# Two fused transformer blocks on one core: the pool mixer's sums of squares moved behind its last band product, and the routing's second low halves moved behind the selection

## The chip, the cores and the metric

The kernel runs on one core of a Trainium2 chip. The core has a tensor engine (PE: matmuls, and beside them weight loads, PEld), VectorE (DVE), ScalarE (ACT), GpSimd (POOL) and SyncE (SP), which issues nearly all DMAs. The engines run side by side and meet at semaphores. The metric is the device time of one launch in microseconds; lower is better.

## The reference

Two blocks over 256 tokens of width 1024, all in float32. The first puts 16 meta tokens ahead (272 rows, `T`), and has a pool mixer layer and an attention layer, each with a feed-forward network. The second has three mixers side by side and then a mixture of experts. The change touches the pool mixer and the router of the experts:

```python
def rms_norm(x, g):
    y = xf * lax.rsqrt(jnp.mean(xf * xf, axis=-1, keepdims=True) + EPS)
    return (y * g.astype(jnp.float32)).astype(x.dtype)
...
    # pool_mixer: trailing causal mean minus the token, per channel group
    outs.append((c - lag) / cnt - hg[:, :, gi])
    y = jnp.einsum('blgc,gcd->blgd', p, w_groups).reshape(B, L, D_MODEL)
...
    # first_block, layer 0
    hs = hs + rms_norm(mix, norm_mix_post[layer])
...
    # hierarchical_moe: 4 groups of 8 experts, the best two of the best group
    g_top = jnp.argmax(g_logits, axis=-1)
    e_val, e_loc = lax.top_k(e_in, TOP_K)
    e_w = jax.nn.softmax(e_val, axis=-1) * g_w[:, None]
    y = routed_experts(xt, e_idx, e_w, w_gate, w_up, w_down)
```

## The kernel before

The program is written by hand: each engine has one block of instructions in a fixed order, and waits on named semaphores (`wait_ge`). Nothing reorders them later, so an instruction that waits holds up all that stands behind it on its engine. Activations lie with the channels on the partitions, eight chunks of 128 channels (`KD`) by tokens. A float32 matmul whose operands aren't split runs in two passes, and the profile counts each. Most weights and activations are split into a high part and a low part (`_h`, `_l`): ACT copies the high part, DVE subtracts it from the whole for the low one.

**The pool mixer** (PE, from L1436). For each chunk `c` PE makes one band product of three matmuls (L1442 to L1444) into one of four PSUM banks. ACT squares the result (L780) and copies it to `mix` (L968). The norm behind it needs the sum of the squares over all channels. POOL adds the squares of chunks 0 to 3 into `sqsum` (L623, L627), and PE multiplies `sqsum` and then the squares of chunks 4 to 7 by a matrix of ones (`sum_squares`, L1372), five products that accumulate in bank 6. The first of them waits for POOL. ACT makes `rstd` of it (L786, L787), DVE scales and adds to the residual (L2021, L611), ACT makes the high part (`xhT`, L887), and the feed-forward network begins on PE (L1310).

**The routing.** After the norm, PE makes the router's logits (L1790) and transposes the normed tokens (L1795, four PSUM banks). ACT copies them as high parts (`h2h`, L1192) and DVE subtracts for the low parts (`h2l`, `tokens_low`, L2112): first halves (channels 0 to 511) for q = 0, 1 and second halves for q = 2, 3. DVE's `routing` (L2089) finds the two experts of each token, as one-hot rows. Meanwhile PE multiplies the projection of the per-layer inputs (`per_layer`, L1807), each product evacuated by ACT (L1198). The one-hot sum (L2138) releases five small products (L1814 to L1818) that count each token's rank within its expert; DVE reads them (L2148, L2151), makes a column number for each token, and from that the selection matrix `psel` (`select`, L2177 and L2180). POOL makes eight diagonal blocks of the columns and weights (L765).

PE opens four banks of the later sum with zeros (L1935), keeps its array busy with ten products that nobody reads (`stay_busy`, L1284), and gathers the selected tokens (L1826, L1827): the first gather takes the first halves, the second gather the second halves. Each is copied out half by ACT (L1207) and half by DVE (L2530) before the next may start. Then come the spread product of the diagonal blocks (L1945) and the loop over 16 teams of two experts (L1854, L1868, L1928), for which SP streams three transfers of 2048 KB per team through six slots.

Of the kernel before, what the change touches and what calls it, by code (L numbers as in the profile page):

```python
# [7 lines left out]
BF16 = mybir.dt.bfloat16  # L8
I32 = mybir.dt.int32
ACT = mybir.ActivationFunctionType  # L10
ALU = mybir.AluOpType
# [3 lines left out]
P = 128  # L15
D = 1024
KD = D // P
N_META = 16
SEQ = 256
T = N_META + SEQ  # L20
NB = SEQ // P
# [17 lines left out]
NE = 32  # L39
# [120 lines left out]
def bass_two_blocks(nc, a, out):  # L160
# [4 lines left out]
    with ctx:  # L165
        def sb(name, shape, dt=F32, within=None):
            return (within or ctx).enter_context(nc.sbuf_tensor(name, shape, dt))
# [3 lines left out]
        def sem(name):  # L171
            if name not in sems:
                sems[name] = ctx.enter_context(nc.semaphore(name))
            return sems[name]
# [32 lines left out]
        iota = sb("iota", [P, 2 * P])  # L207
# [36 lines left out]
        ps = ctx.enter_context(nc.psum_tensor("ps", [P, 8, 512], F32))  # L244
# [67 lines left out]
        zero = take(SEQ)  # L312
# [64 lines left out]
        def square_at(name, c):  # L377

            if name == "mixpost0":
                return gained[:, c, :]  # L380
            return mix[:, c, :] if name in ("mixpre0", "pre1", "norm1", "norm2", "ple") or name.startswith("ffnpre") else sq[:, (SQ0[name] + c) % 4, :]
# [231 lines left out]
        def sums(name, c):  # L613

            return SUMS0[name] + max(c, 1)
# [664 lines left out]
        def stay_busy(pe, bank, n, of=cst):  # L1280

            weights, moving = of[:, 0:P // 2].bitcast(BF16), of[:, 0:min(SEQ, of.shape[1])].bitcast(BF16)
            for _ in range(n):
                pe.matmul(ps[:, bank, 0:moving.shape[1]], weights, moving, start=True, stop=True)  # L1284
# [71 lines left out]
        def _(pe):  # L1356
            mm = pe.matmul

            def sum_squares(name, c, n, rows=P):

                k, last, summed = SQ0[name] + c, dict(NORMS)[name] - 1, SUMMED.get(name, 0)
                if c < summed - 1:
                    return
                first = c == max(summed - 1, 0)
                if first and NORM[name]:
                    pe.wait_ge(sem("r_ready"), NORM[name])
                if c < summed:
                    pe.wait_ge(sem("sq_summed"), sums(name, c))
                else:
                    pe.wait_ge(sem("sq_ready"), k + 1)  # L1370
                src = sqsum[:, 0:n] if c < summed else square_at(name, c)[0:rows, 0:n]
                mm(ps[:, 6, 0:n], ones[0:rows, :], src, start=first, stop=(c == last)).then_inc(sem("sq_used"), summed if c < summed else 1)  # L1372
# [61 lines left out]
            for c in range(KD):  # L1434
                g = c // 2
                if c % 4 == 0:  # L1436
                    pe.wait_ge(sem("u_ready"), 3 + c // 2)
                if c >= 4:
                    pe.wait_ge(sem("mix_ready"), c - 3)
                o, f = ps[:, POOL_BANK[c % 4], :], slice(c * P, c * P + P)  # L1440
                rows = slice(g * BLOCK, (g + 1) * BLOCK)
                mm(o[:, 0:REACH], by_tokens[:, 0, f], opening[:, g, :], start=True, stop=False, skip_group_check=True)  # L1442
                mm(o[:, P:2 * P], by_tokens[:, 1, f], within[:, g, :], start=False, stop=False, skip_group_check=True)
                mm(o[:, 2 * P:T], by_last[rows, c % 2 * P:c % 2 * P + P], within[rows, g, g * BLOCK + 16:(g + 1) * BLOCK],  # L1444
                   start=False, stop=True, skip_group_check=True).then_inc(sem("u_psum"), 1)
                if c >= 6:
                    sum_squares("mixpost0", c - 3, T)
            for c in range(KD - 3, KD):
                sum_squares("mixpost0", c, T)
            pe.wait_ge(sem("brow_ready"), 2)  # L1450
            ffn_pe(pe, mm3, sum_squares, 0, T)
# [335 lines left out]
            for k in range(KD):  # L1787
                pe.wait_ge(sem("xn_ready"), k + 1)
                for b in range(NB):
                    ins = mm(ps[:, 0, b * 36:(b + 1) * 36], mix[:, k, b * P:(b + 1) * P], rw[:, k, :],  # L1790
                             start=(k == 0 and b == 0), stop=(k == KD - 1), skip_group_check=True)
# [38 lines left out]
            def gather(n):  # L1830

                for half in range(2):
                    for i in range(2):
                        ins = pick(ps[:, 5 + half, i * 2 * P:(i + 1) * 2 * P], n % 2 * 4 + half * 2 + i, psel[n // 2 % 2])
                    ins.then_inc(sem("gathered"), 1)
# [86 lines left out]
            def add_rows(b, chunks=range(KD)):  # L1922
# [3 lines left out]
                for c in chunks:  # L1926
                    for y in (yh, yl):
                        mm(ps[:, c // 2, c % 2 * SEQ:(c % 2 + 1) * SEQ], y[:, c * P:(c + 1) * P], places[b % 2][:, :],  # L1928
                           start=False, stop=False, skip_group_check=True)

            pe.wait_ge(sem("h2h_ready"), 4)
            pe.wait_ge(sem("h2l_ready"), 4)
            pe.wait_ge(sem("diag_ready"), 1)
            for c in range(4):
                mm(ps[:, c, :], zero[:, 0:P // 2].bitcast(BF16), zero.bitcast(BF16), start=True, stop=False, skip_group_check=True)  # L1935
            pe.wait_ge(sem("pp_ready"), KD)
            stay_busy(pe, 7, 10)
            pe.wait_ge(sem("psel_ready"), 1)
            gather(0)
            for evacuated in ("xb_ready", "xb_ready_d"):  # L1940
                pe.wait_ge(sem(evacuated), 1)
            gather(1)
# [146 lines left out]
        def routing(dve, chain):  # L2089
# [12 lines left out]
            desc, count, above, many = (scr[:, 400 + NE * i:400 + NE * (i + 1)] for i in range(4))  # L2102
# [5 lines left out]
            def tokens_low(q):  # L2108

                dve.wait_ge(sem("h2h_ready"), q + 1)  # L2110
                part = slice(q // NB * 512, (q // NB + 1) * 512)
                dve.tensor_tensor(h2l[:, q % NB, part], ps[:, 1 + q, :], h2h[:, q % NB, part].bitcast(F32), ALU.subtract)\  # L2112
                   .then_inc(sem("h2l_ready"), 1)

            for q in range(NB):
                tokens_low(q)
            dve.wait_ge(sem("router_psum"), 1)
            chain(dve.tensor_tensor(rl, ps[:, 0, 0:NB * width].rearrange("p (b n) -> p b n", b=NB),
                                    R("router_b", width).unsqueeze(1).to_broadcast([P, NB, width]), ALU.add))
# [8 lines left out]
            chain(dve.tensor_scalar(key44, oh4x, 3e38, -3e38, ALU.mult, ALU.add))  # L2128
            chain(dve.tensor_tensor(el4, rl[:, :, NGRP:].rearrange("p b (g e) -> p b g e", e=EPG), oh4x, ALU.mult))
            chain(dve.tensor_tensor(el, el, key, ALU.add))  # L2130
            dve.wait_ge(sem("filled"), 5)
            chain(dve.tensor_scalar(desc, iota[:, 0:NE], -1.0, float(NE), ALU.mult, ALU.add))
            chain(dve.tensor_reduce(v1, el, AX.X, ALU.max))
            first_of_ties(dve, chain, el, v1, desc, key, onehot(0))
            chain(dve.scalar_tensor_tensor(el, onehot(0), -3e38, el, ALU.mult, ALU.add))
# [5 lines left out]
            for i in range(2):  # L2141
                chain(dve.tensor_tensor(key, onehot(i), ranks[:, 0:NE].unsqueeze(1).to_broadcast([P, NB, NE]), ALU.mult))
                chain(dve.tensor_reduce(base[:, 2 * i:2 * i + 2], key, AX.X, ALU.add))
            for q in range(NB, 2 * NB):
                tokens_low(q)

            dve.wait_ge(sem("rank_psum"), 1)
            dve.tensor_reduce(many[:, 0:1], ps[:, 5, 2 * NE:3 * NE], AX.X, ALU.max)  # L2148
            before = ps[:, 5, 0:NB * NE].rearrange("p (b e) -> p b e", b=NB)
# [18 lines left out]
            dve.tensor_copy(small[:, 176:177], ranks[:, NE + ROUNDS - 1:NE + ROUNDS])  # L2168
            chain(dve.tensor_scalar(small[:, 177:178], ranks[:, NE + ROUNDS - 1:NE + ROUNDS], float(TEAMS * P), None, ALU.add))
            chain(dve.tensor_scalar(small[:, 172:176], small[:, 168:172], float(-TEAMS * P), None, ALU.add))  # L2170
            dve.wait_ge(sem("psel_ready"), 1)
            dve.wait_ge(sem("route_ready"), 1)

# [18 lines left out]
        def _(dve):  # L2192
# [330 lines left out]

            norm_input("norm2")
            routing(dve, chain)

            def gathered(n):
# [236 lines left out]
```

## Time and profile before

| | |
|---|---|
| median of 3 runs | 979.21 us (979.09 to 980.17) |
| the profiled execution | 978.97 us, its span 977.0 us |
| PE busy | 953.0 us, 98% of the span |
| PE weight loads busy | 796.0 us, 81% |
| DVE busy | 516.2 us, 53% |
| ACT busy | 417.9 us, 43% |
| POOL busy | 178.4 us, 18% |
| DMA | 211.77 MB, mean 217 GB/s |

All times of the trace are microseconds from the span's start; L12 is line 12 of the kernel before. A busy engine is one with an instruction under way, not one at its peak. A matmul's row includes the time until its result has left the array, so rows of consecutive matmuls overlap, and the next step starts ahead of the end of the one before. In a merged row the time runs from the start of the first to the end of the last.

### The profile page before, as it was taken

Reading aid. Unit: us, or ns where it says so; the run is one execution under the profiler, and the core shown is the slowest. Engines: PE = TensorE matmul, PEld = TensorE weight load, DVE = VectorE, ACT = ScalarE, POOL = GpSimd, SP = SyncE. Lnnn points to the kernel's source line nnn. Section 1 sums busy time; section 2 is a strip of 40 time slices with the busy share of each in tenths; the row PEclk is TensorE's granted clock in tenths of the full one; section 3 lists DMA queues with packets and bytes.
Section 4 is the critical chain, followed back from the end, with each engine's and each line's share of the span. In section 5 each row is a group of like instructions: output and inputs, shape, how many; then the busy total and the mean of one; then the engine's idle time right before and its main releaser. Section 6 shows DMA issues by size and latency. Waiting matters only on the chain.

```text
span 977.0 us, 16894 instructions
## 1 busy us (share of the span) xinstructions
PE 953.0 (98%) x6930; PEld 796.0 (81%) x6937; DVE 516.2 (53%) x919; ACT 417.9 (43%) x702; POOL 178.4 (18%) x238
## 2 busy tenths in 40 slices
PE   8999999999999999999999999989999999999996
PEld 6899999998988899999998999868754554554475
DVE  4555554436895645555347547874723333233266
ACT  5633333436686643334446546664311211211173
POOL 4143333121002243333121413101200000000010
PEclk9999999999999999999999999999999999999998
DMA  8344453457813344444564432118589999999921
GB/s 328 162 173 172 172 188 118 178 169 218 176 76 110 150 173 172 172 155 163 183 232 173 173 107 78 49 50 338 233 338 411 423 421 422 420 421 420 423 88 44
DMA packets 37069, 211.77 MB, mean 217 GB/s; under 512 B 2560, under 2 KB 16144, under 8 KB 18064
## 3 DMA queue, kind: packets, MB, share of 16 engines
q1 hardware_dynamic: 36432, 210.39, 56.6%
q8 instruction: 44, 0.72, 0.3%
q10 hardware_dynamic: 576, 0.52, 0.2%
q14 instruction: 17, 0.14, 0.0%
HBM read 209.83 MB, written 1.07 MB: 216 GB/s over the span
## 4 chain that ended last, share of the span: by engine, by line
PE 90%; ACT 4%; DVE 2%; issue 1%; POOL 1%; DMA 1%; SPq 0%; DVEq 0%; POOLq 0%; ACTq 0%
PE ps L1380 50%; PE ps L1854 11%; PE ps L1868 6%; PE ps L1928 3%; PE ps L1372 2%; PE ps L1826 2%; PE ps L1310 2%; PE ps L1827 2%; POOL sqsum L627 1%; PE ps L1532 1%; PE ps L1598 1%; PE ps L1464 1%; PE ps L1318 1%; PE ps L1807 1%; DMA ring<-in_w_pool 1%
## 5 line engine op out<-in xcount | busy, mean ns | idle before, releaser
L678 DVE TENSOR_TENSOR wl<-ring,wh 128x2048 fp32r<-128x2048 f32 (+3 forms) x103 | 204.5, 1987 | 170.9 <-ACT wh L797 170.8
L797 ACT ACTIVATE wh<-ring 128x2048 fp32r<-128x2048 f32 (+3 forms) x103 | 171.2, 1665 | 249.3 <-PE ps L1380 246.5
L1380 PE MATMUL ps<-xh,wh 128*128 128x256 f32 (+3 forms) x591 | 167.7, 284 | 0.8 <-DVE xl L2489 0.8
L1380 PE MATMUL ps<-xl,wh 128*128 128x256 f32 (+3 forms) x591 | 166.2, 281 | 0.0
L1380 PE MATMUL ps<-xh,wl 128*128 128x256 f32 (+3 forms) x591 | 166.2, 281 | 0.0
L1380 PEld LDWEIGHTS ps<-xh,wh 128*128 128x128 f32 (+3 forms) x591 | 109.1, 185 | 2.2 <-issue 1.3
L1380 PEld LDWEIGHTS ps<-xh,wl 128*128 128x128 f32 (+3 forms) x591 | 109.2, 185 | 0.1
L1380 PEld LDWEIGHTS ps<-xl,wh 128*128 128x128 f32 (+3 forms) x591 | 109.2, 185 | 0.0
L1380 PE MATMUL ps<-acth,wh 128*128 128x272 f32 (+1 forms) x352 | 100.2, 285 | 0.0
L1380 PE MATMUL ps<-acth,wl 128*128 128x272 f32 (+1 forms) x352 | 100.0, 284 | 0.0
L1380 PE MATMUL ps<-actl,wh 128*128 128x272 f32 (+1 forms) x352 | 99.8, 284 | 0.0
L1380 PE MATMUL ps<-xhT,wh 128*128 128x272 f32 x320 | 92.2, 288 | 0.0
L1380 PE MATMUL ps<-xhT,wl 128*128 128x272 f32 x320 | 92.2, 288 | 0.0
L1380 PE MATMUL ps<-xlT,wh 128*128 128x272 f32 x320 | 92.1, 288 | 0.0
L636 POOL TENSOR_TENSOR mix<-mix 128x272 f32<-128x272 f32 (+1 forms) x44 | 36.8, 835 | 184.9 <-DVE mix L2049 143.9
L1380 PEld LDWEIGHTS ps<-acth,wh 128*128 128x128 f32 x352 | 66.3, 188 | 0.0
L1380 PEld LDWEIGHTS ps<-acth,wl 128*128 128x128 f32 x352 | 66.2, 188 | 0.0
L1380 PEld LDWEIGHTS ps<-actl,wh 128*128 128x128 f32 x352 | 66.1, 188 | 0.0
L2581 DVE TENSOR_TENSOR yl<-ps,yh 128x512 fp32r<-128x512 f32 x32 | 20.6, 685 | 84.4 <-ACT yh L1243 84.4
L1380 PEld LDWEIGHTS ps<-xhT,wl 128*128 128x128 f32 x320 | 60.2, 188 | 0.0
L1380 PEld LDWEIGHTS ps<-xhT,wh 128*128 128x128 f32 x320 | 60.1, 188 | 0.0
L1380 PEld LDWEIGHTS ps<-xlT,wh 128*128 128x128 f32 x320 | 60.1, 188 | 0.0
(451 smaller groups left out, 1852.1 us busy)
## 6 DMA issues: line engine op xcount, KB each, us to landing
wring<-in_w_eg SPq DMA_DIRECT2D x32, 2048.0 KB, 13.2
ring<-in_w_gu SPq DMA_DIRECT2D x22, 2048.0 KB, 7.5
wring<-in_w_ed SPq DMA_DIRECT2D x16, 2048.0 KB, 11.7
ring<-in_w_dn SPq DMA_DIRECT2D x16, 1408.0 KB, 6.1
ring<-in_w_z SPq DMA_DIRECT2D x7, 2048.0 KB, 7.5
ring<-in_w_out SPq DMA_DIRECT2D x4, 1152.0 KB, 5.1
ring<-in_w_q SPq DMA_DIRECT2D x8, 512.0 KB, 6.2
ring<-in_w_o SPq DMA_DIRECT2D x8, 512.0 KB, 16.9
```

The costliest lines, as they stand in the source:

```text
L636: pool.tensor_tensor(mix[:, 6 + j, 0:n], mix[:, 2 + j, 0:n], mix[:, 4 + j, 0:n], ALU.mult)\
L678: ins = dve.tensor_tensor(to, src, h.bitcast(F32), ALU.subtract)
L797: ins = act.activation(to, src, ACT.Copy)
L1310: pe.matmul(ps[:, 2 * j + g, 0:n], w[:, k * 256 + g * P:k * 256 + g * P + P], xa[:, k, 0:n], start=(k == 0 and part == 0), stop=False)
L1372: mm(ps[:, 6, 0:n], ones[0:rows, :], src, start=first, stop=(c == last)).then_inc(sem("sq_used"), summed if c < summed else 1)
L1380: ins = mm(o, p, q, start=first and n == 0, stop=last and n == 2)
L1826: mm(out, h2h[:, k, at], select[:, k, :], start=(k == 0), stop=False)
L1827: ins = mm(out, h2l[:, k, at], select[:, k, :], start=False, stop=(k == NB - 1))
L1854: ins = mm(ps[rows, 4, :], x[:, k, rows], chunk(slot)[:, j, i * 512:(i + 1) * 512], start=(k == 0), stop=(k == KD - 1))
L1868: ins = mm(ps[rows, 6 + i, :], heT[:, k, rows], chunk(slot)[:, j, k * D + i * 512:k * D + (i + 1) * 512], start=(k == 0), stop=(k == 1))
L1928: mm(ps[:, c // 2, c % 2 * SEQ:(c % 2 + 1) * SEQ], y[:, c * P:(c + 1) * P], places[b % 2][:, :], start=False, stop=False, skip_group_check ...
L2581: dve.tensor_tensor(yl[:, i * 512:(i + 1) * 512], ps[:, 6 + i, :], yh[:, i * 512:(i + 1) * 512].bitcast(F32), ALU.subtract).then_inc(sem(" ...
```

## The change

It has two parts. In the pool mixer, PE's first two products of the sums of squares, which stood behind band products 6 and 7, now stand behind band product 7 with the other three. In the routing, DVE splits the second low halves behind the selection and the rest of its tail in place of ahead of the reading of the ranks, and makes the row of descending numbers (`desc`) ahead of the router's logits in place of in the middle of the selection. PE waits for the first halves only before the first gather, opens three banks and makes seven filling products ahead of it, and opens the fourth bank, with a wait for all four low halves, between the first and the second gather. That bank is one of those that the second halves are read from.

```diff
@@ tensor engine, pool mixer
                    start=False, stop=True, skip_group_check=True).then_inc(sem("u_psum"), 1)
-                if c >= 6:
-                    sum_squares("mixpost0", c - 3, T)
-            for c in range(KD - 3, KD):
+            for c in range(KD):
                 sum_squares("mixpost0", c, T)
@@ tensor engine, ahead of the gathers
+            def opened(c):
+                mm(ps[:, c, :], zero[:, 0:P // 2].bitcast(BF16), zero.bitcast(BF16), start=True, stop=False, skip_group_check=True)
+
             pe.wait_ge(sem("h2h_ready"), 4)
-            pe.wait_ge(sem("h2l_ready"), 4)
+            pe.wait_ge(sem("h2l_ready"), NB)
             pe.wait_ge(sem("diag_ready"), 1)
-            for c in range(4):
-                mm(ps[:, c, :], zero[:, 0:P // 2].bitcast(BF16), zero.bitcast(BF16), start=True, stop=False, skip_group_check=True)
+            for c in range(3):
+                opened(c)
             pe.wait_ge(sem("pp_ready"), KD)
-            stay_busy(pe, 7, 10)
+            stay_busy(pe, 7, 7)
             pe.wait_ge(sem("psel_ready"), 1)
             gather(0)
+            pe.wait_ge(sem("h2l_ready"), 2 * NB)
+            opened(3)
             for evacuated in ("xb_ready", "xb_ready_d"):
@@ DVE, routing
             for q in range(NB):
                 tokens_low(q)
+            dve.wait_ge(sem("filled"), 5)
+            chain(dve.tensor_scalar(desc, iota[:, 0:NE], -1.0, float(NE), ALU.mult, ALU.add))
             dve.wait_ge(sem("router_psum"), 1)
...
-            dve.wait_ge(sem("filled"), 5)
-            chain(dve.tensor_scalar(desc, iota[:, 0:NE], -1.0, float(NE), ALU.mult, ALU.add))
             chain(dve.tensor_reduce(v1, el, AX.X, ALU.max))
...
-            for q in range(NB, 2 * NB):
-                tokens_low(q)
-
             dve.wait_ge(sem("rank_psum"), 1)
...
             chain(dve.tensor_scalar(small[:, 172:176], small[:, 168:172], float(-TEAMS * P), None, ALU.add))
+            for q in range(NB, 2 * NB):
+                tokens_low(q)
             dve.wait_ge(sem("psel_ready"), 1)
```

On PE at the end of the pool mixer, `sqsum` being POOL's sum of the first four squares and `work` the band product's operands and then the other squares, there stands before:

```order
L1444 MATMUL ps<-work 128x16
L1372 MATMUL ps<-sqsum,ones 128x272
L1442 MATMUL ps<-work 128x143
L1443 MATMUL ps<-work 128x128
L1444 MATMUL ps<-work 128x16
L1372 MATMUL ps<-work,ones 128x272 x4
```

and after:

```order
L1444 MATMUL ps<-work 128x16
L1442 MATMUL ps<-work 128x143
L1443 MATMUL ps<-work 128x128
L1444 MATMUL ps<-work 128x16
L1372 MATMUL ps<-sqsum,ones 128x272
L1372 MATMUL ps<-work,ones 128x272 x4
```

The last band product (three rows) has moved ahead of the product that waits for POOL.

On DVE in the routing, from the expert bases (L2143) to the start of the ranks (L2148 and on), there stands before:

```order
L2143 TENSOR_REDUCE small<-work 128x2 [waits dve_chain]
L2112 TENSOR_TENSOR h2l<-ps,h2h 128x512 [waits h2h_ready,dve_chain]
L2112 TENSOR_TENSOR h2l<-ps,h2h 128x512 [waits h2h_ready]
L2148 TENSOR_REDUCE work<-ps 128x1 [waits rank_psum]
L2151 TENSOR_TENSOR work<-small,ps 128x64
```

and after, from the end of the tail (L2168 to L2170) to the copy of the first gather (`xb_even`, L2532):

```order
L2168 COPY small<-ranks 128x1
L2169 TENSOR_SCALAR small<-ranks 128x1
L2170 TENSOR_SCALAR small<-small 128x4 [waits dve_chain]
L2115 TENSOR_TENSOR h2l<-ps,h2h 128x512 [waits h2h_ready,dve_chain]
L2115 TENSOR_TENSOR h2l<-ps,h2h 128x512 [waits h2h_ready]
L2532 COPY xb_even<-ps 128x512 [waits gathered,route_ready,psel_ready]
```

The two low halves (L2112, after L2115) have moved from ahead of the ranks to ahead of that copy.

On PE ahead of the first gather, there stands before:

```order
L1935 MATMUL ps<-work 128x512 [waits diag_ready,h2l_ready,h2h_ready]
L1935 MATMUL ps<-work 128x512 x3
L1284 MATMUL ps<-cst 128x512 [waits pp_ready]
L1284 MATMUL ps<-cst 128x512 x9
L1826 MATMUL ps<-psel,h2h 128x256 [waits psel_ready]
```

and after, there and (behind the "...") between the two gathers:

```order
L1930 MATMUL ps<-work 128x512 [waits diag_ready,h2l_ready,h2h_ready]
L1930 MATMUL ps<-work 128x512 x2
L1284 MATMUL ps<-cst 128x512 [waits pp_ready]
L1284 MATMUL ps<-cst 128x512 x6
L1824 MATMUL ps<-psel,h2h 128x256 [waits psel_ready]
...
L1930 MATMUL ps<-work 128x512 [waits h2l_ready]
L1824 MATMUL ps<-psel,h2h 128x256 [waits xb_ready_d,xb_ready]
```

One opening has moved behind the first gather, and three fillers are gone.

## Rows read from the trace of the kernel before

**Rows 1.** The page's chain of work that ended last, by engine (shares of the span)

```profile
PE 90%; ACT 4%; DVE 2%; issue 1%; POOL 1%; DMA 1%; SPq 0%; DVEq 0%; POOLq 0%; ACTq 0%
```

**Rows 2.** Timeline of PE, mixer: start, us, engine, line, op, tiles, count [idle <-releaser]

```profile
25.70 0.39 PE L1444 MATMUL ps<-work 32*128 32x16 f32 x2
27.36 0.70 PE L1372 MATMUL ps<-sqsum,ones 128*128 128x272 f32 x2 [1.27 <-POOL sqsum L627]
27.89 0.41 PE L1442 MATMUL ps<-work 128*128 128x143 f32 x2
...
28.77 2.10 PE L1372 MATMUL ps<-work,ones 128*128 128x272 f32 x8
```

**Rows 3.** The chain in order of time, from the mixer on: start us, us, what

```profile
26.48 0.75 POOL sqsum L627
...
49.35 186.82 PE ps L1380 x1488
```

**Rows 4.** Timeline, DVE, routing, from the router products to the first gather's copy

```profile
689.11 0.23 DVE L2118 TENSOR_TENSOR work<-ps,row 128x72 f32<-128x72 f32 x1 [0.41 <-PE ps L1790]
...
691.20 0.18 DVE L2132 TENSOR_SCALAR work<-iota 128x32 f32<-128x32 f32 x1
...
694.24 0.22 DVE L2138 TENSOR_TENSOR small<-small 128x64 f32<-128x64 f32 x1
...
695.22 0.22 DVE L2143 TENSOR_REDUCE small<-work 128x2 f32<-128x64 f32 x1
695.47 1.29 DVE L2112 TENSOR_TENSOR h2l<-ps,h2h 128x512 fp32r<-128x512 f32 x2
696.68 0.18 DVE L2148 TENSOR_REDUCE work<-ps 128x1 f32<-128x32 f32 x1
...
699.23 0.88 DVE L2180 SCALAR_TENSOR_TENSOR psel<-iota,small,psel 128x256 fp32r<-128x256 f32 x2
...
701.33 0.28 DVE L2170 TENSOR_SCALAR small<-small 128x4 f32<-128x4 f32 x1
702.69 0.69 DVE L2530 COPY xb_even<-ps 128x512 f32<-128x512 f32 x1 [1.08 <-PE ps L1827]
```

**Rows 5.** Timeline, PE, routing, from the projection products to the spread product

```profile
693.91 0.59 PE L1807 MATMUL ps<-work 128*128 128x256 f32 x2
694.52 0.41 PE L1814 MATMUL ps<-small,cst 128*128 128x32 f32 x2
...
695.44 0.39 PE L1818 MATMUL ps<-small,ones 128*128 128x32 f32 x2
...
698.33 2.32 PE L1284 MATMUL ps<-cst 128*128 128x512 bf16 x10
...
703.53 0.36 PE L1826 MATMUL ps<-psel,h2h 128*128 128x256 f32 x1 [0.97 <-DVE xb_even L2530]
...
705.51 1.98 PE L1945 MATMUL ps<-work,ones 128*128 128x512 f32 x4
```

**Rows 6.** Timeline, POOL and DVE, the diagonal blocks, and the first feed-forward network

```profile
700.36 5.09 POOL L765 TENSOR_SCALAR work<-cst,small 128x128 f32<-128x128 f32 x8 [19.42 <-DVE small L2160]
...
49.74 0.43 DVE L2049 TENSOR_TENSOR mix<-ps,rstd 128x272 f32<-128x272 f32 x1
...
51.33 2.29 DVE L678 TENSOR_TENSOR wl<-ring,wh 128x2048 fp32r<-128x2048 f32 x1 [1.16 <-ACT wh L797]
...
49.99 0.78 POOL L642 TENSOR_TENSOR actl<-mix,acth 128x272 f32 x1 [0.18 <-POOL acth L639]
...
51.69 2.56 POOL L636 TENSOR_TENSOR mix<-mix 128x272 f32<-128x272 f32 x1 [0.93 <-ACT mix L895]
```

**Rows 7.** Windows (us, busy by engine, PEclk, DMA share, GB/s) and the longest PE pause

```profile
8.54 3.72 PE L1397 MATMUL ps<-ring,work 128*128 128x256 f32 x16 [2.08 <-DMA ring<-in_w_pool]
...
8.00:16.00 8.00, 7.46 (x72) 6.08 (x73) 3.53 (x9) 2.05 (x7) 1.88 (x3) 1.00 1.02 426
722.00:760.00 38.00, 38.00 (x215) 19.74 (x212) 13.63 (x35) 6.40 (x14) 0.00 (x0) 1.00 1.00 408
```
## The prediction

> **What bounds the kernel now.** The page comes first: the tensor engine (PE) carries 90% of the chain that ended last [rows 1]. So the change can only pay where PE waits for something, or does what it need not. It touches two such places, and behind each the chain view shows PE work without a gap: 186.82 us of one line from 49.35 on [rows 3], and the expert loop, in which PE is busy for 38.00 of 38.00 us [rows 7]. A start that is moved there moves the end by as much, unless something between has its own clock. The DMA is the candidate, since it too is at a share of 1.00 in the expert loop. But a transfer is issued only when PE frees its slot, and PE, busy throughout, never waits for one there [rows 7]: the DMA is near its limit but not late, and it moves with PE.
>
> Place one, the pool mixer. POOL's third addition starts at 26.48 and takes 0.75, so the sum of chunks 0 to 3 is there at 27.23 [rows 3]. PE has finished band product 6 by 26.09, stands idle for 1.27 us, and multiplies that sum at 27.36; only then comes band product 7 (27.89 to 28.77) and behind it the last four sums, 2.10 us to 30.87 [rows 2]. Product 7 needs nothing that is late. It stands behind a wait that isn't its own.
>
> Place two, the routing. VectorE (DVE) ends its last step ahead of the ranks at 695.44, then splits two low halves for 1.29 us and reads the ranks at 696.68 [rows 4], though the rank products ended at 695.83 [rows 5]. From there the chain is serial: the selection matrix is ready at 700.11 (699.23 + 0.88), the tail ends at 701.61, and DVE waits 1.08 us for the first gather, which it copies at 702.69 [rows 4]. PE hasn't waited for the selection: ten filling products from 698.33 keep the array until 700.49 (ten at 0.216, from (2.32 - 0.38) / 9). Then it does wait, 0.97 us, for DVE's copy ahead of the second gather at 703.53 [rows 5].
>
> **Part 1, the mixer.** No instruction is added or taken out; product 7 moves ahead of the wait. It starts at about 26.1 and costs as much as now, 0.88 us (27.89 to 28.77), so it ends by 27.1, inside the idle 1.27 us. What it waits for by itself, the copy of chunk 3 out of its bank, is an early one, and nothing in the 0.53 from the sum's start to the product's (27.36 to 27.89) shows a wait. The sum at 27.36 still waits for POOL, whose work is the same. Then five sums follow without a break. One after a pause takes 0.70, four take 2.10, so each further one (2.10 - 0.70) / 3 = 0.47, and five end at 27.36 + 0.70 + 4 x 0.47 = 29.93 in place of 30.87 [rows 2]: **0.94 us**. Bounds: 0.88 (the product's bare stretch) and 1.00 (with the longer first step of the four behind a product). The fifth sum needs ScalarE's square of chunk 7, which comes as soon as product 7 is out; it has the four sums ahead, 2 us, for it. What is late next is the same serial chain as now, rstd, DVE, ScalarE, PE, 0.94 earlier.
>
> **Part 2, DVE in the routing.** The row of descending numbers (0.18, its place in the chain 0.21, from 691.20 to 691.41) moves into a gap: ahead of 689.11 DVE waits 0.41 us for the router products [rows 4]. I cost it at nothing there; without that gap it would cost its 0.21 again. The one-hot sum, now at 694.24 to 694.46, comes 0.21 earlier. PE can use 0.18 of that, since the projection products ahead leave the array at 694.34 (the last step starts at 694.13, one step is 0.216) and the rank product starts at 694.52 [rows 5]. So the ranks end at 695.65. DVE is free at 695.23, with the low halves gone from that place, and reads the ranks at about 695.72 (0.06 for the hand-over, as from 694.46 to 694.52). That is 0.96 earlier than 696.68, not the full 1.29 + 0.21: **the wait for the rank products takes the place of the low halves.** The selection is then ready at 699.15.
>
> **Part 3, PE.** One of four openings and three of ten fillers go from ahead of the first gather: 4 x 0.216 = 0.86, with the 0.18 of the ranks 1.04. The array is free at 699.45 and the selection is there, so the first gather begins 0.96 to 1.04 earlier. Without the shorter fill it would have been the fill that set it: 0.3 or so of the selection's gain would have gone. The fourth opening and its wait for all low halves now stand between the gathers, in the wait for DVE's copy.
>
> **Part 4, the low halves' new place.** DVE's tail ends at 701.61 - 0.96 = 700.65, the two splits take 1.21 to 1.29, and the copy of the first gather, queued behind them, starts at 701.92, while that gather's data could be taken from 701.7 on (702.69, where DVE waited for it, less 0.96 to 1.04). So the copy comes **0.77 us** earlier, and DVE, not PE, sets it. What follows (the second gather, the spread product, the first expert product) moves by 0.77 if POOL is in time. POOL's eight diagonal blocks (5.09 from 700.36 to 705.45) end just as PE wants them at 705.51 [rows 5, 6]. They start behind the selection, so 0.96 earlier, and have 0.2 us more room than now.
>
> The blocks now run beside the splits, and a POOL instruction can be held up by DVE. Beside L678, a split of weights (2.29 from 51.33) both of whose inputs lie in SBUF, L636 took 2.56. Beside L2049, which as the low halves reads PSUM and one SBUF tile, L642, of the same shape, took 0.78 [rows 6]. I take no delay. The Trainium skill (SBUF — State Buffer, Who interferes with whom) has the same two cases, and adds that whoever comes second blocks fully. By that, the two additions of the next selection (two SBUF inputs) could hold the last diagonal block for as long as they take; by the 0.88 of the pair [rows 4] that would be an end of POOL at about 705.1 (an estimate), and part 4 would be worth 0.4 in place of 0.77. The trace has the two side by side already, and the 5.09 contains what they cost there.
>
> **Sum.** 0.94 + 0.77 = 1.71 us. Against the profiled execution, 978.97 (span 977.0 and 1.97 around it): 977.26. That execution lies 0.24 below the median of the runs, 979.21, by which I forecast **977.5**, or 0.17% less. About 0.2%, 1.96 us, is what a measurement of this kernel can tell from no change, so the likeliest result is just inside.
>
> **Rivals.**
> - The routing gives nothing back. If the splits or the diagonal blocks are slowed by each other, the first copy or the spread product comes as late as now. For it: both ends are tight (0.2 us of room). Against it: [rows 6]. Time 979.21 - 0.94 = 978.3.
> - PE sets the second gather after all: the splits overlap the tail, the copy starts when the first gather ends, 0.96 earlier, and the mixer gives its upper 1.00. Time 977.2.
> - The change in the mixer doesn't do what it says: something else holds the first feed-forward products, such as the weights' second tile, and 0.94 is lost ahead of 49.35. Against it: from 49.35 on PE runs for 186.82 us without a gap, so the weights come in time there [rows 3]. Time 978.4.
> - The other side: the granted clock falls from 2.4 to 1.2 GHz because fewer fillers bridge the wait between the gathers. The second gather (1.98, 703.53 to 705.51) and the spread product (1.98) would take twice as long: 979.21 - 1.71 + 3.96 = 981.5. It decides from a pause longer than any that the trace shows at full clock. That is 2.1 us, ahead of L1397, with the clock at 1.00 in the stretch behind it [rows 7]; the pause here will be 1.1 or so. The Trainium skill (TensorE: Matmul & The Clock Gate, Part 1) says that the throttled state is the default and activity releases it; the stretches of [rows 7] show the full one.
>
> **How the numbers follow.** The forecast 0.55 (its own range 977.0 to 978.0), routing lost 0.14, PE sets it 0.19, mixer lost 0.06, slower 0.06. Below 977.25 lie nearly all of the second rival and a third of the forecast's own range: faster 0.35. Slower 0.06, the rest, 0.59, within 0.2%. The range, 976.8 to 978.5, takes in all but the last rival and the outer ends.
>
> **What would show it.** In the trace of after: band product 7 at about 26.1 and the sums from 27.36 to 29.9 without a break; the rank read at 0.96 less than now plus the 0.94 of the mixer (about 694.8); the selection, the first gather, the copy at 0.96, 1.0 and 0.77 earlier still; the two splits between the tail and that copy, with no DVE idle of 1.08 left; POOL's blocks done before the second gather. I am wrong if the sums start later than 27.4, if DVE's copy waits for PE, if the spread product waits for POOL, or if a stretch behind 49 or 707 has grown.

## The result, and the profile after

| | before | after |
|---|---|---|
| median, 15 runs each on one chip | 979.09 us (977.31 to 981.72) | 976.72 us (974.55 to 979.00) |
| the profiled execution, its span | 978.97, 977.0 | 976.23, 974.5 |

The changed kernel is faster: the ratio is 0.9973, interval 0.9964 to 0.9981, so 1.9 to 3.5 us are gone. The forecast was 977.5, the range 976.8 to 978.5; the measured 976.72 lies just below it.

The chain that ended last is shared by the engines as before [rows 1]:

```profile
PE 90%; ACT 4%; DVE 3%; issue 1%; POOL 1%; DMA 1%; SPq 0%; DVEq 0%; POOLq 0%; ACTq 0%
```

The mixer in the timeline of after (start, us, engine, line, tiles, [idle <-releaser]; lines behind the mixer have other numbers than before, by up to 5):

```profile
26.07 0.39 PE L1444 MATMUL ps<-work 32*128 32x16 f32 x2
26.69 0.70 PE L1372 MATMUL ps<-sqsum,ones 128*128 128x272 f32 x2 [0.22 <-POOL sqsum L627]
27.22 2.00 PE L1372 MATMUL ps<-work,ones 128*128 128x272 f32 x8
...
29.26 0.40 ACT L786 ACTIVATE rstd<-ps 128x272 f32<-128x272 f32 x1 [1.71 <-PE ps L1372]
```

and rstd in that of before:

```profile
30.91 0.40 ACT L786 ACTIVATE rstd<-ps 128x272 f32<-128x272 f32 x1 [1.16 <-PE ps L1372]
```

The row at 26.07 is now the end of band product 7. The pause of 1.27 us [rows 2] has become 0.22, and the five sums follow each other without a break. From the first sum to rstd it is 29.26 - 26.69 = 2.57 us; before it was 30.91 - 27.36 = 3.55. That is 0.98 less.

The routing, in the same timeline, PE, DVE and POOL together:

```profile
682.42 0.63 PE L1788 MATMUL ps<-rw,mix 128*128 128x36 f32 x4 [0.58 <-DVE mix L2024]
...
686.92 0.17 DVE L2121 TENSOR_SCALAR work<-iota 128x32 f32<-128x32 f32 x1
687.48 0.23 DVE L2123 TENSOR_TENSOR work<-ps,row 128x72 f32<-128x72 f32 x1 [0.39 <-PE ps L1788]
...
694.10 0.19 DVE L2148 TENSOR_REDUCE work<-ps 128x1 f32<-128x32 f32 x1 [0.49 <-PE ps L1816]
...
696.66 0.88 DVE L2182 SCALAR_TENSOR_TENSOR psel<-iota,small,psel 128x256 fp32r<-128x256 f32 x2
...
697.61 0.47 PE L1824 MATMUL ps<-psel,h2h 128*128 128x256 f32 x1
...
697.79 5.10 POOL L765 TENSOR_SCALAR work<-cst,small 128x128 f32<-128x128 f32 x8 [18.57 <-DVE small L2160]
...
699.08 1.29 DVE L2115 TENSOR_TENSOR h2l<-ps,h2h 128x512 fp32r<-128x512 f32 x2
700.28 0.68 DVE L2532 COPY xb_even<-ps 128x512 f32<-128x512 f32 x1
...
700.42 0.39 PE L1930 MATMUL ps<-work 128*128 128x512 bf16 x1 [0.56 <-DVE h2l L2115]
701.11 0.36 PE L1824 MATMUL ps<-psel,h2h 128*128 128x256 f32 x1 [0.30 <-DVE xb_even L2532]
...
701.93 1.00 DVE L2182 SCALAR_TENSOR_TENSOR psel<-iota,small,psel 128x256 fp32r<-128x256 f32 x2
...
703.09 1.88 PE L1948 MATMUL ps<-work,ones 128*128 128x512 f32 x4
...
704.90 1.51 PE L1852 MATMUL ps<-wring,xb_even 128*64 128x512 f32 x6
```

To be read against [rows 4, 5] and three more rows of the timeline of before,

```profile
684.12 0.64 PE L1790 MATMUL ps<-rw,mix 128*128 128x36 f32 x4 [0.58 <-DVE mix L2021]
...
700.30 0.47 PE L1826 MATMUL ps<-psel,h2h 128*128 128x256 f32 x1
...
707.42 1.08 PE L1854 MATMUL ps<-wring,xb_even 128*64 128x512 f32 x4
```

each counted from the first router product (684.12 before, 682.42 after): the read of the ranks at 11.68 for 12.56, and it now waits 0.49 for PE; the last two selection instructions at 14.24 for 15.11; the first gather at 15.19 for 16.18; DVE's copy at 17.86 for 18.57, with no idle time ahead of it; the second gather at 18.69 for 19.41; the first expert product at 22.48 for 23.30. So 0.82 us are gone at the end.

Behind the mixer nothing has changed. The long line runs for the same 186.82 us [rows 3], 1.62 earlier, in the chain of after:

```profile
26.69 2.54 PE ps L1372 x10
...
47.73 186.82 PE ps L1380 x1488
```

The clock in the wait between the gathers is the full one, and the expert loop is as full as in [rows 7] (windows of after: us, busy by engine, PEclk, DMA share, GB/s):

```profile
697.00:707.00 10.00, 9.14 (x52) 5.72 (x52) 7.66 (x25) 2.91 (x5) 5.10 (x8) 1.00 0.00 1
720.00:760.00 40.00, 40.00 (x230) 21.38 (x228) 13.30 (x34) 6.28 (x13) 0.00 (x0) 1.00 1.00 411
```

The two spans differ by 2.52 us, and the marks split that: 0.67 ahead of the sums, 0.98 in them, 0.05 from rstd to the router, 0.82 in the routing. The 0.67 isn't the change's: the first pool product began at 7.70 in place of 8.54, when its weights had landed, and 0.67 of these 0.84 were left at the first sum. So by the trace the change is worth 1.80 us, and the timed runs say 2.4. Either that is chance, or something is missing.

### The profile page after: what moved, and what is told of

Same layout as the page of the kernel before. It is cut to its first block, busy times and chain, and to the rows that moved or that the text cites. A ratio compares the mean times of both kernels' runs of the same rounds, so it can differ in the third digit from the quotient of the medians.

```text
span 974.5 us, 16888 instructions
## 1 busy us (share of the span) xinstructions
PE 953.2 (98%) x6927; PEld 796.2 (82%) x6934; DVE 515.5 (53%) x919; ACT 418.1 (43%) x702; POOL 180.2 (18%) x238
## 4 chain that ended last, share of the span: by engine, by line
PE 90%; ACT 4%; DVE 3%; issue 1%; POOL 1%; DMA 1%; SPq 0%; DVEq 0%; POOLq 0%; ACTq 0%
PE ps L1380 50%; PE ps L1852 11%; PE ps L1866 6%; PE ps L1926 3%; PE ps L1372 2%; PE ps L1824 2%; PE ps L1310 2%; PE ps L1825 1%; POOL sqsum L627 1%; PE ps L1530 1%; PE ps L1596 1%; PE ps L1318 1%; PE ps L1462 1%; PE ps L1504 1%; PE ps L1997 1%
```

## The experiments

**The theories.** A: the change gives the 1.80 of the trace, and the rest is chance. B: the early start belongs to the change. A third: the parts help each other. The first four kernels led to C: in many executions of the kernel before, PE's pause in the mixer costs the full clock as well, and the shorter pause spares that.

Two numbers of every run are used below: its time, and the mean of the granted clock over the execution. Of the thirteen profiles (before, after, and one of each kernel below) it was 0.997 or more in the six whose windows of 2 us from 8 to 34 us are all at 1.00, and 0.996 or less in the seven in which some of these are lower. So in these the mean tells whether an execution lost its full clock early on, though not where.

**The kernel before, once more (e0_null), and the changed one (e1_again).** No edit.

> The kernel before, unchanged, timed against itself. It shows what the comparison can tell apart, and how far the start of the program (the first pool product, which waits for its weights: 8.54 us before, 7.70 after) moves from one execution to the next. Theory A (the change gives 1.8 us, 0.98 in the mixer and 0.82 in the routing, and the other 0.7 us between the two profiled executions is the arrival of the first weights, which is luck): the first pool product starts somewhere from 7.5 to 8.7 here too, though nothing is changed, and the ratio may lie 0.0005 off 1. Theory B (the start is part of the change): it starts at 8.5 as before, within 0.1, and the ratio is 1 within 0.0003.

> The changed kernel once more. Theory A: from POOL's sum to rstd 2.57 us (3.55 before) and from the router's first product to the first expert product 22.48 (23.30 before), as in the first profile; the ratio at 0.9982, 1.8 us; the first pool product somewhere from 7.5 to 8.7. Theory B: the ratio at 0.9974, 2.5 us, and the first pool product at 7.7.

Measured: 1.0010 (0.9998 to 1.0021) and 0.9969 (0.9959 to 0.9979). In e1_again the first pool product began at 7.39, the mixer's stretch was 2.57 and the routing's 22.47. In e0_null, the unchanged kernel, it began at 6.97, earlier than in any of the others: the start varies without the change, and theory B falls. But the program ended no earlier, at 977.28 for 977.03. Where the early start went stands in its timeline:

```profile
26.09 0.98 PE L1372 MATMUL ps<-sqsum,ones 128*128 128x272 f32 x2 [1.20 <-POOL sqsum L627]
26.86 0.68 PE L1442 MATMUL ps<-work 128*128 128x143 f32 x2
...
28.44 2.75 PE L1372 MATMUL ps<-work,ones 128*128 128x272 f32 x8
```

These are the rows of [rows 2] once more, 0.98 for 0.70 and 2.75 for 2.10. The windows say why, first those of e0_null, then those of the kernel before as profiled first (PEclk is the third number from the end):

```profile
24.00:26.00 2.00, 0.89 (x6) 0.67 (x6) 0.00 (x0) 2.00 (x6) 1.66 (x3) 1.00 1.05 451
26.00:28.00 2.00, 1.91 (x7) 1.54 (x7) 0.00 (x0) 0.20 (x1) 0.00 (x0) 0.59 0.94 401
28.00:30.00 2.00, 2.00 (x6) 1.69 (x7) 0.00 (x0) 0.87 (x2) 0.00 (x0) 0.56 1.02 434
30.00:32.00 2.00, 1.95 (x10) 1.22 (x10) 0.00 (x0) 0.75 (x2) 0.00 (x0) 1.00 1.01 434
```

```profile
26.00:28.00 2.00, 0.73 (x4) 0.59 (x4) 0.00 (x0) 1.42 (x4) 1.07 (x2) 1.00 1.01 434
28.00:30.00 2.00, 2.00 (x12) 1.68 (x11) 0.00 (x0) 0.87 (x2) 0.00 (x0) 1.00 1.00 426
```

It is the same program and the same pause, 1.20 and 1.27 us. In one execution the clock behind it fell to about its half, 1.2 GHz, for most of 4 us, in the other it stayed at 2.4. From the first sum to rstd e0_null took 31.22 - 26.09 = 5.13 us in place of 3.55: the fall cost 1.58 there.

**Each part alone (e2_mixer, e3_routing).** The first is the kernel before with the hunk of the change in the pool mixer alone, the second with all the others alone.

> The kernel before with the mixer's part of the change alone. Theory A: from POOL's sum to rstd 2.57 us in place of 3.55, the routing's stretch 23.30 as before, 0.98 us in all, ratio 0.9990. Theory B: 1.6 to 1.7 us, ratio 0.9983, with the first pool product at 7.7.

> The kernel before with the routing's part of the change alone. Both theories: from the router's first product to the first expert product 22.48 us in place of 23.30, 0.82 us, ratio 0.9992. A third theory, that the two parts help each other (an earlier start changes how later transfers meet), has this run and the one with the mixer alone add up to clearly less than the whole change of the same chip.

Measured: the mixer alone 0.9981 (0.9970 to 0.9992), or 1.9 us (0.8 to 2.9); the routing alone 0.9994 (0.9983 to 1.0005), or 0.6. In the traces each part does what it does in the whole: 2.60 from the first sum to rstd and 23.30 in the routing for the first, 3.55 and 22.48 for the second. The two make 2.5, the whole measured 3.0 (2.1 to 4.0) on the same chip: nothing shows that they help each other. The routing's interval holds its 0.82. The mixer's middle is twice its 0.98, but its interval holds 0.98 too.

**The pause filled, the order kept (e4_filler, e9_filler_again).**

```diff
 # kernel before, PE, behind band product 6
+                if c == 6:
+                    stay_busy(pe, 3, 5)
                 if c >= 6:
                     sum_squares("mixpost0", c - 3, T)
```

> The kernel before, in its old order, with one thing added: five filling products (0.216 us each, 1.08 in sum) on PE in the pause of 1.27 us ahead of the sum of chunks 0 to 3. Nothing else waits for them, so the work that follows the pause starts when it did. Theory A (the two moves give 1.80 us and the rest of the measured difference is luck) and theory B (the start belongs to the change): the time is that of the kernel before, a ratio of 1.000, and the mean granted clock of its runs is spread as that kernel's (0.997 or more in 5 of 46 timed runs so far). Theory C (in the pause PE loses its full clock in many executions of the kernel before, for 1.58 us more in the profile of its repetition, and the change shortens the pause to 0.22 us): the sums still end 3.55 us ahead of rstd, without a fall of the clock behind the pause; the mean granted clock is 0.997 or more in about two thirds of the runs, as in the changed kernel (18 of 26); and the time is 0.7 to 1.1 us less than before, a ratio of about 0.999.

> The kernel before with the five filling products in the mixer's pause once more, since the interval of its first timing (0.9982 to 1.0004) holds both theories. Theory C: 0.9991 (0.85 us less), and a mean granted clock of 0.997 or more in about two thirds of the runs. Theory A: 1.000.

The timeline of e4_filler: five products that nobody reads lie where PE stood still, and all the rest is as long as in [rows 2].

```profile
25.90 0.39 PE L1444 MATMUL ps<-work 32*128 32x16 f32 x2
26.23 1.25 PE L1284 MATMUL ps<-cst 128*128 128x512 bf16 x5
27.53 0.70 PE L1372 MATMUL ps<-sqsum,ones 128*128 128x272 f32 x2
...
28.94 2.10 PE L1372 MATMUL ps<-work,ones 128*128 128x272 f32 x8
```

Measured: 0.9993 (0.9982 to 1.0004) and 0.9990 (0.9980 to 1.0000). No useful work moved, the first sum to rstd is 3.55 as ever, and yet the mean clock is 0.997 or more in 14 of 24 runs. In the kernel before it is so in 17 of the 110 runs beside these experiments. The interval of each timing by itself still takes in no change, and e0_null, in which nothing was changed, lay 0.9 us off. By the means of the runs the two are 0.7 and 1.1 us below the kernel before, and taken together 0.9 (0.3 to 1.5). In the clock each of the two stands apart: 7 of 12 runs for 8 of 35, and 7 of 12 for 4 of 29.

**Filled, with the routing's part (e7_filler_routing).** The same five products in e3_routing.

> The routing part of the change alone, and the same five filling products in the mixer's pause, with the order of the mixer as before. Theories A and B: the time of the routing part alone, 0.82 us less than before by its trace, a ratio of 0.9992. Theory C: 0.82 and 0.7 to 1.1 more for the clock kept up, 1.5 to 1.9 us less than before, a ratio of 0.9980 to 0.9985, and a mean granted clock of 0.997 or more in about two thirds of the runs (the routing part alone: 2 of 12).

Measured: 0.9981 (0.9971 to 0.9992), 1.9 us, and 0.997 or more in 8 of 12 runs, where the routing alone, on another chip, had 2 of 12. Both as theory C wanted.

**The pause put back, in the new order (e8_pause), beside the changed kernel (e10_after_again).**

```diff
 # changed kernel, PE, behind band product 7
+            pe.wait_ge(sem("mix_ready"), KD)
             for c in range(KD):
                 sum_squares("mixpost0", c, T)
```

> The changed kernel with the pause put back into the mixer while the new order stays: ahead of the first sum PE waits until ScalarE has copied chunk 7 too (in the changed kernel's profile that copy ends at 27.54, and band product 7 at 26.46), so it stands idle for some 1.1 us behind band product 7, about as long as the kernel before does behind band product 6 (1.27). By the trace alone (theory A) this costs 0.9 us: the first sum starts 0.9 later, at about 1.15 behind the end of product 7, the sums take 2.57 to rstd as in the changed kernel, and the routing keeps its 0.82. Theory C adds: the mean granted clock is 0.997 or more in few of the runs (15 of 93 in the two kernels that have the pause so far, 56 of 86 in those that have it filled or shortened), which costs 0.8 us more on average, so 1.7 us more than the changed kernel in sum, a ratio of about 0.999 to the kernel before. Without theory C the clock is spread as in the changed kernel, and the ratio is 0.998.

> The changed kernel once more, beside the two others on one chip. Theory C: 2.6 us less than before (1.80 by the trace and 0.85 by the clock), a ratio of 0.9973, of which the filling products alone give a third. Theory A: 1.80 us less, 0.9982.

The timeline and the windows of e8_pause:

```profile
26.48 0.39 PE L1444 MATMUL ps<-work 32*128 32x16 f32 x2
28.07 1.25 PE L1372 MATMUL ps<-sqsum,ones 128*128 128x272 f32 x2 [1.20 <-ACT mix L968]
29.11 3.18 PE L1372 MATMUL ps<-work,ones 128*128 128x272 f32 x8
```

```profile
26.00:28.00 2.00, 0.87 (x6) 0.65 (x6) 0.00 (x0) 1.97 (x6) 0.83 (x2) 1.00 1.03 442
28.00:30.00 2.00, 1.93 (x4) 1.51 (x5) 0.00 (x0) 0.00 (x0) 0.00 (x0) 0.52 1.07 459
30.00:32.00 2.00, 2.00 (x7) 1.55 (x6) 0.00 (x0) 0.00 (x0) 0.00 (x0) 0.63 0.95 410
32.00:34.00 2.00, 2.00 (x10) 0.69 (x7) 0.75 (x2) 0.83 (x2) 0.00 (x0) 1.00 0.92 393
```

A pause of 1.20 us, made by another engine in another order, and the clock falls behind it: the sums take 4.25 to rstd in place of 2.57. Measured: 0.9987 (0.9978 to 0.9996) for e8_pause, 0.9973 (0.9963 to 0.9982) for the changed kernel on the same chip. So the pause costs 1.5 us by the means of the two (978.59 - 977.09; 0.8 to 2.2), where the trace without a fall has 0.9; without an effect on the clock 0.998 was expected, with it 0.999. The interval holds both, and the clock's share, 4 of 11 runs at 0.997 or more against 9 of 12, is less extreme than the "few" of the expectation. By itself this run doesn't decide between the theories. The changed kernel does against theory A: A's 0.9982 lies above the intervals of the first timing and of e1_again (up to 0.9981 and 0.9979), and at the end of this one.

**Two further moves (e5_further).**

```diff
 # changed kernel, PE: sums 4 and 5 ahead of the one that needs POOL
-            for c in range(KD):
-                sum_squares("mixpost0", c, T)
+            for c in (4, 5, 3, 6, 7):
+                sum_squares("mixpost0", c, T, ends=(4, 7))
 # DVE, routing: one of the two low halves ahead of the read of the ranks
+            tokens_low(NB)
             dve.wait_ge(sem("rank_psum"), 1)
...
-            for q in range(NB, 2 * NB):
-                tokens_low(q)
+            tokens_low(NB + 1)
```

> The changed kernel with two more moves of the same kind. In the mixer, the two sums that need nothing of POOL (chunks 4 and 5) go ahead of the sum of chunks 0 to 3, so that PE no longer waits the 0.22 us for POOL behind band product 7. In the routing, one of the two low halves goes back ahead of DVE's read of the ranks, into the 0.49 us that DVE now waits there for the rank product. By all theories: the mixer's stretch 0.2 us shorter than the changed kernel's; the read of the ranks 0.1 to 0.2 later, the copy of the first gather about 0.4 earlier by DVE's own work (0.65 less ahead of it), unless the first gather's data then come last: with it 2.1 us from its first product, that is 0.3 earlier at most. Together 0.4 to 0.6 us less than the changed kernel in the trace, and a ratio of about 0.9965 to 0.997 to the kernel before. Theory C adds only that the clock stays up as often as in the changed kernel.

Measured: 0.9976 (0.9963 to 0.9988), no better than the changed kernel. The mixer's half worked: from the start of the last band step to rstd 2.91 us (27.48 to 30.39) in place of 3.19. The routing's half gave nothing, 22.52 in place of 22.48, by this timeline:

```profile
697.83 5.04 POOL L765 TENSOR_SCALAR work<-cst,small 128x128 f32<-128x128 f32 x8 [18.71 <-DVE small L2163]
...
699.93 0.69 DVE L2534 COPY xb_even<-ps 128x512 f32<-128x512 f32 x1
...
700.77 0.36 PE L1826 MATMUL ps<-psel,h2h 128*128 128x256 f32 x1 [0.53 <-DVE xb_even L2534]
...
702.92 1.99 PE L1950 MATMUL ps<-work,ones 128*128 128x512 f32 x4
```

and by the first weight load of its spread product:

```profile
702.92 0.30 PEld L1950 LDWEIGHTS ps<-work,ones 128*128 128x128 f32 x2 [0.21 <-POOL work L765]
```

From the first router product, at 682.31, the copy comes at 17.62 and the second gather at 18.46, each 0.23 or 0.24 earlier than in the changed kernel. But the spread product stands at 20.61 for 20.67: POOL's diagonal blocks end at 697.83 + 5.04 = 702.87, and it had to wait for them. They start behind the selection, which came 0.14 later for the low half ahead of it (the blocks at 697.83 - 682.31 = 15.52 for 15.37). My expectation had left POOL out.

**More filling at the start (e6_start).** `stay_busy(pe, 7, 40, ones)` in place of 32, ahead of the first weights.

> The changed kernel with 40 in place of 32 filling products at the very start, where PE waits for the first weights (0.11 us each at full clock, up to 0.9 more). The granted clock fell in the pool products in two of the six profiles so far (1.0 and 1.7 us of wait ahead of them), but not in the kernel before's profile (2.1 us of wait). Theory C: if that wait is what loses the clock there, the mean granted clock is 0.997 or more in nearly all runs, and the time is 0 to 0.5 us less than the changed kernel's, less what the fillers cost where the weights come early (they end at about 8.0, the first pool product started between 6.97 and 8.81). If that wait has no part in it, the clock is spread as in the changed kernel, and the time is the same or up to 0.5 us longer. Theory B (the start matters by itself): the first pool product never starts earlier than 7.9, and the time is 0.3 or so longer.

Measured: 0.9978 (0.9969 to 0.9987), with 10 of 12 runs at 0.997 or more, for 27 of 38 of the changed kernel. That is in the direction of a spared fall in the pool products, but the difference is too small to call, and the time isn't shorter. No version beat the changed kernel.

**All runs together.** Executions of 0.997 or more, by what lies in the mixer's pause:

| pause of 1.1 to 1.3 us, if the pool products kept their clock | runs | no pause, a filled one, or 0.25 at most | runs |
|---|---|---|---|
| kernel before | 17 of 110 | changed kernel, three timings | 27 of 38 |
| routing alone | 2 of 12 | mixer alone | 7 of 12 |
| pause put back | 4 of 11 | filler, twice; filler and routing | 14 of 24; 8 of 12 |
| | | two further moves; more filling | 6 of 12; 10 of 12 |
| sum | 23 of 133 | sum | 72 of 110 |

Split by that mean clock, the kernel before takes 977.94 us on average at 0.997 or more and 979.42 below; the changed kernel 976.08 and 977.88. So among runs with the clock kept the change gives 1.86 us (the trace: 1.80), among the others 1.54, and a lost clock costs 1.48 or 1.80 (the trace of e0_null: 1.58). The means of all runs are 979.20 and 976.60, 2.60 apart. Weighted by the changed kernel's runs, 27 x 1.86 and 11 x 1.54 in 38 make 1.77; and the share of executions with a lower mean went from 93 of 110 to 11 of 38, 0.556 less, which at 1.48 makes 0.82. Together 2.59. That the two make up the 2.60 shows nothing, since they split the same runs; what could have come out otherwise is the 1.86 for the trace's 1.80 and the 1.48 for its 1.58.

The split hides one thing. The clock fell behind the mixer's pause in two of the seven profiles with a lower mean (e0_null, e8_pause), and in the pool products, ahead of all that the change touches, in the other five. One of these, e3_routing, has the mixer of the kernel before (windows at 0.80, 0.50 and 0.85 from 14 to 20 us), and its pause was nearly gone:

```profile
27.17 0.70 PE L1372 MATMUL ps<-sqsum,ones 128*128 128x272 f32 x2 [0.22 <-POOL sqsum L627]
```

PE came late there, and POOL was almost done; the clock didn't fall a second time. So in such an execution the new order has little left to save: from the first pool product to rstd e3_routing took 23.00 us and e10_after_again, with a fall at the same place, 22.74. The falls in the pool products are in the counts of both columns. Without e6_start, whose start differs, the right column has 36 low runs of 98, 0.37, and the kernel before 0.85; so some 0.48 of its runs may be put down to the pause. With 0.98 for the order where the pool products kept their clock, the mixer's part comes to 0.63 x 0.98 + 0.37 x 0.26 + 0.48 x 1.58 = 1.5 us. This is an estimate from a few profiles; e2_mixer measured 1.9 (0.8 to 2.9).

## Why the prediction was right or wrong

**What bounds the kernel: right.** A start that is moved moves the end. From rstd to the router it is 653.16 for 653.21 us, and from the first expert product to ACT's first copy of the last sum (L1243, at 935.45 and 937.96) 230.55 for 230.54.

**Part 1, the mixer: the term was mis-sized.** Its order went as foretold: band product 7 directly behind 6, the first sum still behind POOL, five sums without a break, 0.98 us less in the trace for a forecast of 0.94 (0.88 to 1.00). The step that failed is the pricing of the pause by the rows of one execution. In that one the clock stayed at 1.00, ahead of the mixer [rows 7] and behind its pause (the windows above), so the pause seemed to cost its own length only. In most executions of the kernel before an early fall of the clock is there, and the one that follows this pause costs 1.58 more. The part alone measured 1.9 us (0.8 to 2.9). By the shares above, the spared falls are worth some 0.8 us, and the fillers, which spare them without moving any work, gave 0.9. The sum against the median then carried the error on: a median of runs most of which had lost the clock was put beside a profile that hadn't.

I did weigh the clock, but as a loss between the gathers, and with the sentence that it "decides from a pause longer than any that the trace shows at full clock", 2.1 us. That was the wrong inference: that a pause was once survived at full clock doesn't show that it always is. Behind 1.20 us the clock fell in e0_null and in e8_pause. The Trainium skill (TensorE: Matmul & The Clock Gate, Part 1) says that the throttled state is the default and that activity releases it. On the release the trace agrees, with 0.59 and 0.56 behind the pause of e0_null and 1.00 again from 30 us on, after PE had worked without a gap.

**Part 2, DVE: right, a little too large.** The descending numbers lie in the gap at 686.92, and the gap of 0.39 is still there behind them. The low halves gone, DVE waits 0.49 for the rank products. The read of the ranks gained 0.88 and the selection 0.87, for 0.96.

**Part 3, PE: right.** The first gather came 0.99 earlier (0.96 to 1.04).

**Part 4, the copy: right in kind, 0.06 too large.** It came 0.71 earlier for 0.77, set by DVE's two splits and with no idle time ahead of it. The second gather moved by 0.72, and the first expert product by 0.82. The last 0.10 came behind the second gather, where the spread product took 1.88 for 1.98. Why is open.

POOL was in time: its blocks took 5.10 for 5.09 beside the splits, and ended at 702.89, 0.20 ahead of the spread product, as the sum had it. The sign that was to show it, "done before the second gather", was put too strictly: the second gather began at 701.11, and the blocks ended within it, as they did before. The price by the Trainium skill (SBUF — State Buffer, Who interferes with whom), 0.4 in place of 0.77, didn't come. That page has the full blocking among DVE's two-port modes; of an instruction with two SBUF inputs it says that it contends with a POOL instruction that reads SBUF, and the prediction carried the one over to the other. The view of the blocks' line (count: shortest, median, longest in ns, first and last start) shows what there is of it:

```profile
L765 POOL TENSOR_SCALAR work<-cst,small x8: 609/610/872, 697.8 to 702.0; 128x128 f32<-128x128 f32 x8
```

The longest took 872 ns for 610 in the median (867 for 615 before), while DVE's two additions with two SBUF inputs ran from 701.93 to 702.93, in 1.00 us. So a block is slowed by some 0.26 us, and not by the whole of the 1.00. DVE's 1.00 in place of 0.88 isn't shown to come of it: in e5_further the two additions took 0.88 beside a longest block of 861 ns.

**The rivals.** PE didn't set the second gather: it waits 0.30 for DVE's copy. The routing did give something. The mixer's gain wasn't lost ahead of 49.35. Between the gathers PE waits 0.56 and 0.30, and the clock is at 1.00 from 697 to 707. No rival had the fall that the change removes: the faster side lacked it.

## What to carry to other kernels

Here a wait of PE of 1.2 us cost its length and, in a share of the executions, also the clock behind it. One profile shows one outcome; the mean granted clock of every timed run shows the share, but not the place. So ahead of pricing a pause, look at the clocks of all the runs, and ask whether the profile belongs to the larger group. If a pause can't be taken away by order, products that nobody reads can give back the clock's part, about 0.9 us here where the change gave 2.6. They are in the way where the pause isn't there: in e7_filler_routing, whose clock fell in the pool products, the first sum came 20.25 us behind the first pool product, for 19.45 in e3_routing. And where a wait of 0.2 us is left on another engine, as on POOL's blocks, the next move ends there.

## What was not expected of the hardware

The clock fell behind a pause of 1.20 us, and stayed up behind 1.27 in another execution of the same program. It also fell where PE had just had no pause: in five of the thirteen profiles it went down in the pool products, as here in e10_after_again, the changed kernel. There PE had waited 1.09 us for the first weights and had been busy from 7.83 on, from 12.48 to 14.5 with products of a single column (L1420) (windows):

```profile
14.00:16.00 2.00, 2.00 (x30) 1.73 (x31) 0.00 (x0) 1.37 (x4) 0.00 (x0) 0.83 0.86 357
16.00:18.00 2.00, 2.00 (x6) 1.65 (x5) 0.00 (x0) 2.00 (x3) 0.00 (x0) 0.50 1.17 460
18.00:20.00 2.00, 2.00 (x9) 1.31 (x8) 1.53 (x1) 1.11 (x3) 1.19 (x1) 0.82 1.02 434
```

From the first pool product to the first sum this execution took 20.14 us, and the first one of the changed kernel, at full clock, 18.99. What decides it stays open: the five had waited 0.78 to 1.72 us for the first weights, while three executions with 2.03 to 2.50 kept their clock there, and so did the five with 0.62 or less.

Four of the thirteen executions were 1.1 to 2.7 us shorter than the others between rstd and the router (650.55 and 651.88 to 651.92, for 653.05 to 653.28), in kernels of both orders. This too is a spread of the runs that the change has no part in; its cause wasn't looked for.
